# Attention probabilities: row sums folded into the turn to columns by a product with a diagonal matrix

### What is the reference?

```python
qg = q.reshape(B, T, N_KV_HEADS, GROUP, HEAD_DIM).astype(jnp.float32)
s = jnp.einsum('btngd,btknd->btngk', qg, k_sel.astype(jnp.float32)) * (HEAD_DIM ** -0.5)
s = jnp.where(valid[:, :, None, None, :], s, -jnp.inf)
p = jax.nn.softmax(s, axis=-1)
o = jnp.einsum('btngk,btknd->btngd', p, v_sel.astype(jnp.float32))
```

### What does the change do?

The scaling on ScalarE is gone. VectorE, behind the reciprocals, multiplies the 128x128 identity by them, row by row, which gives a diagonal matrix for each head; TensorE multiplies each tile of unscaled exponentials with it in place of the transpose. The exponentials are the stationary operand in both forms.

```diff
+        diag = place("diag", [P, 2, P], 6 * TB + 14592)
...
                     for c in range(j + 1):
                         w = min(P, WIDTH[j] - c * P)
-                        mm = transpose(ps[0:w, c * n:c * n + n], E[0:n, s, c * P:c * P + w])
+                        mm = pe.matmul(ps[0:w, c * n:c * n + n], E[0:n, s, c * P:c * P + w], diag[0:n, s, 0:n],
+                                       start=True, stop=True)
                     mm.then_inc(turn_filled[s], 1)
...
                     rec_steps(ACT_AHEAD.get(block, ()))
-                    for s in range(2):
-                        wait(act, "recips", L, BLOCKS, block + 1)
-                        act.activation(E[0:n, s, 0:w], E[0:n, s, 0:w], ACT.Copy, scale=row_st[0:n, s, 3:4])\
-                            .then_inc(S["probs"], 1)
...
                     vec.reciprocal(row_st[0:n, :, 3], row_st[0:n, :, 2]).then_inc(S["recips"], 1)
+                    wait(vec, "recips", L, BLOCKS, block + 1)
+                    for s in range(2):
+                        TS(diag[0:n, s, 0:n], C("ident")[0:n, 0:n], row_st[0:n, s, 3:4], None, ALU.mult).then_inc(S["probs"], 1)
                     rec_steps(DVE_BEHIND.get(block, ()))
```

### What did one profiled run look like?

How to read it: one execution, slowest core, us unless ns; L and a number is a source line. 1 busy time by engine, 2 the same in 40 slices (tenths; PEclk the granted TensorE clock), 3 DMA queues, 4 the chain that set the end, 5 groups by cost and what they waited for, 6 DMA issues and landing times. The chain is left out here.

```text
span 2333.2 us, 40390 instructions
## 1 busy us (share of the span) xinstructions
PE 2149.9 (92%) x15670; PEld 2012.3 (86%) x15670; DVE 1201.9 (52%) x2165; ACT 809.3 (35%) x1265; POOL 761.1 (33%) x414
## 2 busy tenths in 40 slices
PE   3999899988888999999999898998888899999998
PEld 3987799966688999999999778996767899999998
DVE  3385577775435644035346666876543654412533
ACT  3233223365423433222323332334543333322224
POOL 1632238200014443344355223650000434334433
PEclk9998999876779999999999999997667999999999
DMA  4322135200323232232242212441022323223322
GB/s 123 102 68 60 46 87 174 65 27 7 95 88 95 86 90 76 86 92 81 73 142 64 75 46 69 138 126 38 1 84 80 98 73 90 85 68 99 90 63 82
DMA packets 308923, 188.63 MB, mean 81 GB/s; under 512 B 15681, under 2 KB 295329, under 8 KB 307777
## 3 DMA queue, kind: packets, MB, share of 16 engines
q1 hardware_dynamic: 299168, 160.03, 24.2%
q0 software_dynamic: 4224, 16.78, 2.1%
q10 hardware_dynamic: 5408, 10.16, 1.3%
HBM read 167.47 MB, written 18.10 MB: 80 GB/s over the span
## 5 line engine op out<-in xcount | busy, mean ns | idle before, releaser
L630 POOL TENSOR_TENSOR w_lo<-raw,w_hi 128x1024 fp32r<-128x1024 f32 (+3 forms) x290 | 630.0, 2174 | 1449.9 <-ACT w_hi L1336 1449.5
L772 PE MATMUL acc<-normed,w_hi 128*128 128x268 f32 x5696 | 968.5, 293 | 22.2 <-POOL w_lo L630 20.8
L772 PEld LDWEIGHTS acc<-normed,w_hi 128*128 128x128 f32 x5696 | 812.2, 192 | 53.5 <-issue 28.6
L1336 ACT ACTIVATE w_hi<-raw 128x1024 fp32r<-128x1024 f32 (+1 forms) x290 | 293.2, 1012 | 978.3 <-PE acc L772 978.2
L772 PE MATMUL acc<-normed,w_lo 128*128 128x268 f32 x2848 | 590.5, 289 | 0.0
L772 PEld LDWEIGHTS acc<-normed,w_lo 128*128 128x128 f32 x2848 | 451.6, 191 | 0.0
L772 PE MATMUL acc<-hidden,w_hi 128*128 128x268 f32 x1408 | 237.4, 291 | 15.5 <-DVE hidden L2387 15.5
L772 PEld LDWEIGHTS acc<-hidden,w_hi 128*128 128x128 f32 x1408 | 202.5, 193 | 16.4 <-issue 16.4
L772 PE MATMUL acc<-hidden,w_lo 128*128 128x268 f32 x704 | 146.5, 290 | 0.0
L2387 DVE TENSOR_TENSOR hidden<-act_f,hidden 128x536 f32 x44 | 93.1, 2116 | 50.6 <-ACT hidden L1657 50.6
L2380 DVE TENSOR_TENSOR silu<-silu,rnorm 128x536 f32<-128x536 f32 x44 | 83.3, 1894 | 59.2 <-ACT silu L1654 59.2
(11 more groups left out here) (321 smaller groups left out, 2993.7 us busy)
## 6 DMA issues: line engine op xcount, KB each, us to landing
raw<-in_w_in_dram SPq DMA_DIRECT2D x90, 512.0 KB
raw<-in_w_gu_dram SPq DMA_DIRECT2D x88, 512.0 KB
raw<-in_w_down_dram SPq DMA_DIRECT2D x32, 384.0 KB
raw<-in_w_down_dram SPq DMA_DIRECT2D x32, 320.0 KB
gate_scratch<-gate_out ACTq DMA_DIRECT2D x32, 268.0 KB
normed<-gate_scratch SPq DMA_DIRECT2D x4, 2144.0 KB, 8.3
raw<-in_w_o_dram SPq DMA_DIRECT2D x16, 512.0 KB
raw<-in_w_pa_dram SPq DMA_DIRECT2D x16, 256.0 KB
```

The source lines that it names most:

```text
L630: pool.tensor_tensor(w_lo[s][:, 0:kt, :], raw[slot][:, 0:kt, :], w_hi[s][:, 0:kt, :].bitcast(f32), ALU.subtract).then_inc(lo_done, 1)
L772: mm = pe.matmul(acc[o][:, half, 0:HT], w[s][:, k, :], mov[:, part, k0 + k, half * HT:(half + 1) * HT], start=start and n == 0, stop=stop ...
L1336: act.activation(w_hi[slot % 2][:, 0:kt, :], raw[slot][:, 0:kt, :], ACT.Copy).then_inc(hi_done, 1)
```

### How fast was the old version?

| | before |
|---|---|
| median time | 2323.55 us |
| profiled execution: time, span | 2335.03 us, 2333.2 us |
| TensorE busy (products) | 2149.9 us, 92% |
| VectorE busy | 1201.9 us, 52% |
| ScalarE busy | 809.3 us, 35% |
| mean granted TensorE clock | 0.917 |
| attention stage of the first layer | about 470 to 670 us |
| in it: TensorE, VectorE, ScalarE busy | 170.9, 105.1, 98.4 of 200 us |
| in it: granted clock, stretches of 20 us | 0.50 to 0.84 |

### What did the forecast say?

TensorE was taken to set the pace in the attention stage (busy 171 of 200 us). Extra records cost 32 us, less 25 us saved: some 5 to 7 us slower, forecast 2329 us, range 2310 to 2345 us.

### Did it help?

Slower: a run takes 0.56% more time than it did.

The changed kernel takes 2335.88 us (median of four runs, 2334.92 to 2340.68) against 2323.52 us (2323.24 to 2325.16): 12.4 us slower, ratio 1.0056 with a 95% interval of 1.0038 to 1.0073, which is 9 to 17 us.

What follows compares the result with a forecast made beforehand.

Steps and rivals of the forecast that it cites:

- second records: On TensorE, a plain float32 product takes two records where a transpose takes one: 16 us more per layer, 32 in both.
- The full records: In the turn on TensorE, 80 more 128-wide records per layer at 0.165 us each: 13 us per layer.
- The narrow ones: In the turn on TensorE, 40 more records per layer for tiles with few queries: 3 us per layer.
- The net gain: In TensorE's waits ahead of the turn, time saved by taking the scaling off ScalarE: 25 us together.
- The shorter link: From reciprocals to turn, a VectorE diagonal of 0.2 us replaces ScalarE's scaling: about 0.45 us in 25 waits, 11 us.
- VectorE's diagonals: On VectorE, making the diagonal matrices adds 16 us of work, mostly hidden.
- The order: In four blocks per layer, the turn no longer waits behind the recurrence's exponentials on ScalarE: some 1.7 us each, 14 us.
- The way to the other side: Earlier turns free the exponentials' buffer, the next block starts earlier, waits shrink 45 us: about 2312 us; faster by over 0.2%: 0.3.

### Why was the prediction right, and where its size came from?

**Slower, as forecast: shown.** The prediction set two terms of about 30 us against each other, 32 us for second records and 25 us for what the scaling's removal saves, and read 5 to 7 us slower. The measured outcome is 12.4 us slower (9 to 17), within the range.

**The main cause is the second record of each plain float32 product.** A transpose is one weight load and one product on TensorE, a product with a diagonal is two of each, and they stand in the program order of the engine that sets the pace. With only the transposes replaced by products with the identity, all else as before, the kernel took 2352.96 us, 26 us more than before (ratio 1.0110, 1.0082 to 1.0138). With the changed kernel's products turned back into transposes and all else kept, it took 2303.43 us, 24 us less than before (ratio 0.9896). So the same change with one record a tile would have been a gain.

**The cost, 32 us predicted.** Against the run with transposes, the products lengthen the two attention stages by 32.1 us in the traces, and by about 37 us (plus or minus 8) in the timed runs. The way of pricing held: count the extra records, and take their cost at either clock from rows of neighbours. The full records, put at 26 us over both layers, cost 25.8 us of busy time. The narrow ones, put at 6 us, cost 13.4: 0.17 us each, as much as a full one, where the prediction had 0.075. So the same way of pricing, with the narrow records put right, gives 39 us of the records' own busy time, part of which overlaps with their neighbours'. That the idle time would not absorb them held too: with the identity products TensorE was idle 60.0 us in the stages, against 61.6 before.

The Trainium skill says, in "FP8 and Floating Point Precision", section TensorE Precision Notes, that true FP32 takes four passes through the array; the section Terms of "TensorE: Matmul & The Clock Gate" gives, under xbus, the transpose mode as four times faster for FP32. No record here shows single passes. Against the factor of four the trace agrees in direction and differs in size: a plain product of a 128x128 tile has two records where the transpose has one, of the same mean of 357 ns, and four tiles took 2.02 us in place of 1.08.

**The net gain, 25 us predicted.** It came out at 23 to 24 us: the stages of the run with diagonals and transposes are 23.1 us shorter than before, its time 24 us less. The total was right; the pieces were not.

- The shorter link, put at 0.45 us in each of 25 waits, 11 us: in one block with 256 keys it measured 0.22 us (0.75 us from the reciprocals to the turn, against 0.97). In the 17 waits that stand ahead of the turn in both traces and have no recurrence steps ahead, it is 0.11 to 0.51 us each and 5.5 us together. A diagonal takes 0.283 us, not 0.2, and 0.2 us pass between the starts of reciprocals and diagonals.
- VectorE's diagonals, put at 16 us of work and "mostly hidden": in waiting they are. With the diagonals left out as well, and the turn waiting for the reciprocals alone, TensorE's idle time in the stages fell by only 4.6 us. But the kernel took 2291.52 us, 12 us less by the medians, and the stages 14.8 us less, 10.2 of it busy time of the same products at a higher granted clock (0.75 and 0.73 against 0.73 and 0.70).
- The order, 14 us, since the turn no longer stands behind the recurrence's exponentials: about half of that. With the turn of the changed kernel made to wait again for them and for the last block's copy, TensorE's idle time in the stages rose by 7.0 us. With order alone mended in the kernel before (scaling ahead of those steps) it fell by 8.1 us. Of the four blocks of a layer, one had hardly a wait to lose (0.2 to 0.3 us); in the other three the waits ahead of the turn went from 1.2, 2.6 and 3.7 us to 0, 0 and 1.3 with the change. In time the two runs differ, by 13.9 us of the stages (6.5 plus or minus 7 by the ratios) and by a gain of 3 us (0 to 7), because TensorE's busy time rose in both, by 6.9 and 6.4 us, which adds to the loss in one and takes from the gain in the other.
- What the prediction did not price: ScalarE's 42 us of scaling gone from the stages. In one block with recurrence steps ahead, from reciprocals to the next block's exponentials, it is 6.86 us before, 6.22 with the order alone, 5.45 after the change. Of the 23.1 us of net gain 15.4 are idle time and 7.7 are busy time of the same products, at a granted clock of 0.73 and 0.70 against 0.70 and 0.71. An estimate from these numbers: the link (5.5 us) and the order (7 to 8 us) account for some 13 of the 15.4 us of idle time, which leaves 2 to 3 us for ScalarE's freed time and 7.7 us for the busy time. No run separates the clock from the rest.

That these pieces add up to the predicted 25 us is luck: the link and the order were put at twice what they gave, and what made up for most of that, 7.7 us of busy time, was not in the sum.

**The size, 5 to 7 us predicted against 12.4.** The traces give 9.0 us for the stages, as 32.1 less 23.1. The timed runs give 12.4, with 37 plus or minus 8 for the records and 24 for the gain; the distance between 9.0 and 12.4 is within the uncertainty of the runs. The mis-sized term that would close the gap between 5 to 7 us and 12.4 is that of the narrow records, 7 us too low, but the runs are too coarse to show that it alone does. A difference of two terms near 30 us cannot be had closer than their errors.

**The way to the other side** was that earlier turns would shrink the waits by 45 us in all (with 32 us of cost that gives about 2310.5 us, not the 2312 stated). TensorE's waits ahead of the turn went from 49.8 to 34.5 us, and its whole idle time in the stages from 61.6 to 43.9 us. The waits did shrink, by less than half of that, and whether the exponentials' buffer, free earlier, did it is not shown. What remains of a wait, in the blocks shown, is the exponentials and what stands ahead of the reciprocals, which the change does not touch.

### What carries over to other kernels?

Before a scaling is folded into a transpose as a product with a diagonal, count the records of both forms in the trace. On float32 data the product had twice as many, and on an engine that is busy 84% of the stage this cost 32 us to save 23. Count narrow tiles as well: a record of 16 columns cost as much here as one of 128. Price the operation that is taken away on its own engine's list too: moving ScalarE's scaling brought 3 us, while taking it away altogether, with nothing in its place, brought 38. And split a difference of two traces into idle and busy time of the engine that sets the pace before it is put down to a wait.

### What was not expected of the hardware?

- The same products on TensorE did not cost the same. Five traces have the same TensorE work in the two stages, and it is busy 331.6 and 326.8 us (kernel before, twice), 333.2 (scaling first), 319.1 (no scaling, the diagonals made but the tiles transposed) and 308.9 (the same without the diagonals), at granted clocks of 0.69 and 0.68, 0.70 and 0.71, 0.71 and 0.68, 0.73 and 0.70, 0.75 and 0.73. Idle time does not order them: it is 60.9, 61.6, 53.5, 46.2 and 41.6 us, and the scaling-first run idles less than the kernel before and is busy longest.
- With products in place of transposes the granted clock of the stages was higher: from 0.70 and 0.71 to 0.73 and 0.73 with the identity, and from 0.73 and 0.70 to 0.75 and 0.73 with diagonals. The Trainium skill says in "TensorE: Matmul & The Clock Gate", Part 4: PE-mode transpose, that a transpose does not count as busy in the same way for the clock. The two pairs agree with that, but the products also keep TensorE busy 31 to 34 us longer, and two traces of the kernel before differ by 0.01 and 0.03, so they do not show it alone.
- Two executions of the same kernel, 2335.0 and 2325.8 us, differ by 6.0 us ahead of the first attention stage alone. A small difference between two kernels should not be read from one trace of each.
